# Summing the shift and scale vectors over partitions: one-column matmuls replaced by transposes and a reduction on VectorE

### What does this kernel compute?

```python
cond = jax.nn.silu(c)
for i in range(DEPTH):                                   # DEPTH = 2
    mod = (cond @ mod_w[i] + mod_b[i])[:, None, :]
    sh_m, sc_m, g_m, sh_f, sc_f, g_f = jnp.split(mod, N_MOD, axis=-1)
    h = x * (1.0 + sc_m) + sh_m
    y = attention(h) if i == 0 else short_conv(h)
    x = layer_norm(ALPHA * x + (1.0 + g_m) * y, ln_g[i, 0], ln_b[i, 0])
    h = x * (1.0 + sc_f) + sh_f
    y = jnp.square(jax.nn.relu(h @ w1[i] + b1[i])) @ w2[i] + b2[i]
    x = layer_norm(ALPHA * x + (1.0 + g_f) * y, ln_g[i, 1], ln_b[i, 1])
```

### What does the change do?

In a block of a shift or a scale, TensorE no longer multiplies the eight 128 x 128 pieces of `mod_acc` (stationary) by a column of ones. It transposes the eight pieces into two PSUM banks. VectorE then reduces each bank of 128 x 512 along the free dimension to 128 x 4 sums in SBUF, waits for them, and adds the bias as before. Blocks of gates are as they were. A block uses the banks 4 and 7, or 4 and 1 for the one among the attention heads.

```diff
+    def reduced(b):
+        return sum(not is_gate(i) for i in range(0, b + 1))
...
+        sums = sb("sums", [P, WT])
...
-        mod_ps = bank[4]
...
+        def turned_sums(b):
+            return bank[4], bank[1 if b == HEADS_BLOCK else 7]
...
+        mod_reduced = sem("mod_reduced")
...
             def write_block(b):
 
                 dve.wait_ge(mod_sums, b + 1)
+                if not is_gate(b):
+                    for i, ps in enumerate(turned_sums(b)):
+                        dve.tensor_reduce(sums[:, i * GT:(i + 1) * GT], ps[:, :].rearrange("p (m n) -> p m n", m=GT),
+                                          mybir.AxisListType.X, ALU.add).then_inc(mod_reduced, 1)
+                    dve.wait_ge(mod_reduced, 2 * reduced(b))
                 if b < QUARTERS:
                     for part, unit in ((0, SHIFT_M), (1, SCALE_M)):
                         t = unit * KT + b * GT
-                        dve.tensor_tensor(mod[:, t:t + GT], mod_ps[:, GT * part:GT * (part + 1)],
+                        dve.tensor_tensor(mod[:, t:t + GT], sums[:, GT * part:GT * (part + 1)],
                                           vec[:, V_MODB + t:V_MODB + t + GT], ALU.add).then_inc(mod_done, 1)
...
                 t = unit * KT + half * WT
-                dve.tensor_tensor(mod[:, t:t + WT], mod_ps[:, 0:WT], vec[:, V_MODB + t:V_MODB + t + WT],
+                dve.tensor_tensor(mod[:, t:t + WT], sums[:, 0:WT], vec[:, V_MODB + t:V_MODB + t + WT],
                                   ALU.add).then_inc(mod_done, 1)
...
                     for t in range(WT):
-                        ins = pe.matmul(mod_ps[:, t:t + 1], mod_acc[:, 0, t * P:(t + 1) * P], ones[:, 0:1],
-                                        start=True, stop=True)
+                        dst = turned_sums(b)[t // GT][:, t % GT * P:(t % GT + 1) * P]
+                        ins = pe.transpose(dst, mod_acc[:, 0, t * P:(t + 1) * P], ident[:])
                 ins.then_inc(mod_sums, 1)
```

### What does the profiler show before the change?

One profiled execution on the slowest core, in us unless ns is written; L12 is line 12 of the kernel. 1 busy time (PEld: TensorE's weight loads), 2 busy tenths in 40 slices (PEclk: granted clock), 3 DMA queues, 4 the chain that ended last, 5 costly groups with the idle time before them and its releaser, 6 DMA issues.

```text
span 2352.1 us, 28117 instructions
## 1 busy us (share of the span) xinstructions
PE 2259.5 (96%) x10981; PEld 1904.0 (81%) x10981; DVE 1678.0 (71%) x1671; ACT 1138.9 (48%) x1424; POOL 25.2 (1%) x55
## 2 busy tenths in 40 slices
PE   3999999989999999999999999998999999999997
PEld 3999877768888888888877888886888888888885
DVE  6888988868776776777777688776755555555556
ACT  2677454365445435435445444435544543643542
POOL 0000011000000000000000000000000000000000
PEclk7999999999999999999999999999999999999998
DMA  9999987768888888888858888875777677666662
GB/s 359 388 361 356 369 318 248 280 262 304 286 295 266 297 289 277 288 288 274 279 160 326 290 285 286 288 238 214 241 236 240 210 238 229 219 188 188 188 225 88
DMA packets 276899, 627.08 MB, mean 267 GB/s; under 512 B 18960, under 2 KB 19488, under 8 KB 274464
## 3 DMA queue, kind: packets, MB, share of 16 engines
q1 hardware_dynamic: 273536, 606.15, 75.7%
q10 hardware_dynamic: 3232, 19.15, 2.0%
HBM read 623.12 MB, written 2.10 MB: 266 GB/s over the span
## 4 chain that ended last, share of the span: by engine, by line
PE 91%; DVE 3%; ACT 2%; issue 1%; DMA 1%; POOL 0%; ACTq 0%; DVEq 0%
PE bank L1059 26%; PE bank L1061 26%; PE bank L1060 26%; PE bank L1049 3%; PE bank L1051 3%; PE bank L1052 3%; PE bank L1069 2%; PE bank L1081 1%; ACT stage L584 1%; DMA mod_raw<-in_mod_w 1%; DVE mod_acc L707 1%; DVE w_low L746 1%; PE bank L1078 1%; ACT w_high L482 0%; POOL probs L388 0%
## 5 line engine op out<-in xcount | busy, mean ns | idle before, releaser
L746 DVE TENSOR_TENSOR w_low<-raw,w_high 128x1024 fp32r<-128x1024 f32 x768 | 935.2, 1223 | 548.3 <-ACT w_high L482 547.7
L482 ACT ACTIVATE w_high<-raw 128x1024 fp32r<-128x1024 f32 x768 | 809.6, 1059 | 1066.1 <-PE bank L1061 1049.7
L1059 PE MATMUL bank<-w_high,h_high 128*128 128x512 f32 x1664 | 660.7, 397 | 25.4 <-DVE w_low L746 17.9
L1061 PE MATMUL bank<-w_high,h_low 128*128 128x512 f32 x1664 | 653.1, 392 | 0.0
L1060 PE MATMUL bank<-w_low,h_high 128*128 128x512 f32 x1664 | 652.5, 392 | 0.0
L1059 PE MATMUL bank<-w_high,hid_high 128*128 128x512 f32 x1152 | 450.1, 391 | 0.0
L1061 PE MATMUL bank<-w_high,hid_low 128*128 128x512 f32 x1152 | 448.6, 389 | 0.0
L1060 PE MATMUL bank<-w_low,hid_high 128*128 128x512 f32 x1152 | 448.5, 389 | 0.0
L707 DVE SCALAR_TENSOR_TENSOR mod_acc<-mod_raw,cond,mod_acc 128x1024 f32<-128x1024 f32 x336 | 428.8, 1280 | 11.6 <-DMA mod_raw<-in_mod_w 10.9
L1059 PEld LDWEIGHTS bank<-w_high,h_high 128*128 128x128 f32 x1664 | 315.4, 190 | 95.5 <-issue 31.8
L1061 PEld LDWEIGHTS bank<-w_high,h_low 128*128 128x128 f32 x1664 | 315.0, 189 | 66.5
(11 more groups left out here) (110 smaller groups left out, 1010.7 us busy)
## 6 DMA issues: line engine op xcount, KB each, us to landing
raw<-in_mlp_w SPq DMA_DIRECT2D x512, 512.0 KB, 4.3
mod_raw<-in_mod_w SPq DMA_DIRECT2D x384, 512.0 KB, 6.2
raw<-in_attn_w_qkv SPq DMA_DIRECT2D x96, 512.0 KB, 6.7
raw<-in_conv_w_in SPq DMA_DIRECT2D x96, 512.0 KB, 5.1
raw<-in_attn_w_o SPq DMA_DIRECT2D x32, 512.0 KB, 6.2
raw<-in_conv_w_out SPq DMA_DIRECT2D x32, 512.0 KB, 4.9
gate_row<-in_mod_b ACTq DMA_DIRECT2D x4, 1024.0 KB, 4.4
y<-in_mlp_b ACTq DMA_DIRECT2D x4, 1024.0 KB, 13.0
```

The costliest lines, as they stand in the source:

```text
L482: act.activation(w_high[:, n % SLOTS], raw[:, n % NCH], ACT.Copy).then_inc(high_done, 1)
L746: dve.tensor_tensor(w_low[:, n % SLOTS], raw[:, n % NCH], w_high[:, n % SLOTS].bitcast(F32), ALU.subtract).then_inc(raw_used, 1)
L1059: pe.matmul(dst, high[:, k, c], wh, start=k == 0, stop=False, skip_group_check=True)
L1061: return pe.matmul(dst, low[:, k, c], wh, start=False, stop=k == KT - 1, skip_group_check=True)
```

### How long did it take before?

| | before |
|---|---|
| time, median of 3 runs | 2352.86 us (2350.97 to 2353.81) |
| the profiled execution, its time | 2353.88 us |
| its span in the profile | 2352.1 us |
| mean granted TensorE clock | 0.985 |
| PE (TensorE) busy | 2259.5 us, 96% |
| DVE (VectorE) busy | 1678.0 us, 71% |
| ACT (ScalarE) busy | 1138.9 us, 48% |
| moved by DMA | 627.08 MB, mean 267 GB/s |

### What happened to the run time?

About level: a run takes 0.44% less time than it did.

The changed kernel takes 2343.22 us, the median of 6 runs (2342.19 to 2344.34), against 2354.07 us for the kernel before in the same comparison (6 runs, 2350.97 to 2356.74). The ratio is 0.9956 with a 95% interval of 0.9945 to 0.9966: 10.4 us less, between 8.0 and 12.9.

A forecast was written before the change was run, and what follows sets the result against it. TensorE was taken to bound the kernel where the change acts. Gains of 12.7 us between weight products and 0.2 at the start, less 1.5 among the heads, made 11.4 us: 2341.5 us predicted, range 2337 to 2349.

The forecast's parts named there:

- The price per sum: Each shift or scale sum gives TensorE back about 0.91 us; fourteen lie between weight products, 12.7 us in all.
- the two places charged: Reductions lie on the path twice, at 1.5 us each: before the first h and among the attention heads.
- 24 us in all: VectorE's two added reductions with their waits, about 1.5 us per block over sixteen blocks, nearly all off the path.
- 1.5 us before the first h: At the first block the reductions cost 1.5 us, against about 1.7 us from the shorter sum: net 0.2 us gained.
- 1.5 among the attention heads: At the block among the heads the reductions cost 1.5 us on the path, with nothing credited for the shorter sum.
- the 1.7 us that a shorter first sum was to give back: Before the first h, the shorter sum on TensorE saves about 1.7 us.
- those off the path: Reductions at other blocks cost no time, as VectorE is 71% busy, waited for sums and runs up to four chunks ahead.
- The other ways: Two alternative outcomes: transfers setting the early pace, about 2346 us, or VectorE delaying weights at all sixteen blocks, 2364 us.
- 2364 us forecast for that: VectorE's 1.5 us delays the next weights' low half at all sixteen blocks and TensorE waits each time: 11 us more.
- 2346 us forecast: If transfers set the pace early on, the first blocks' 5 us would not come back, giving about 2346 us.

### Why was the prediction right, and where its terms were not?

**The main cause, shown.** The change makes the kernel faster because a sum over partitions holds TensorE, which sets the pace almost everywhere, for 0.79 us in place of 1.70. The hold time goes with the number of records that the profile has for the sum. Eight f32 products left sixteen records and took 1.70 us; eight transposes leave eight and take 0.79. With the one-column products kept but given fp32r operands, they left eight records, a sum took 0.81 us and the kernel 2339.1 us against 2352.5. With the transposes written as plain f32 products with the identity, it was sixteen records, 1.70 us and 2356.0 us against 2352.5. One column or 128 made no difference.

**The price per sum was right.** The forecast took 0.91 us for each of the fourteen sums between weight products. With the change in the last eight blocks alone, these gave 7.7 us, 0.95 to 1.0 each: the 0.91 us, and a few hundredths because the products right behind a one-column sum ran a little further apart.

**VectorE's work is mostly off the path, as forecast, but of the two places charged one cost nothing and one half its charge, and two others were missed.** The forecast gave the reductions 24 us in all, of which 3.0 on the path: 1.5 us before the first h, and 1.5 among the attention heads. The two of one block take 1.3 us. The reductions' whole price was 3.6 us (1.4 to 5.6), measured with TensorE's hold time left as it was before (the identity product). Their sum was about right, their places were not:

- Before the first h, the scaled input of the Q and K products, the reductions cost nothing: from the first sum to the first weight product it was 11.86 us before and 11.84 with the reductions and the old hold time, since VectorE otherwise waits there for transfers of `mod_w` (1.43 us), which run at 387 GB/s. For the same reason the 1.7 us that a shorter first sum was to give back did not come: with it and no reductions it was still 11.86 us. In the changed kernel it was 12.23 us, but 11.84 in another kernel with the same code up to there.
- Among the heads they cost half of what was charged, 0.7 us: from the sum there to the next it was 49.0 us with the change and 48.4 with the reductions of that block and the next two left out, 50.0 and 49.3 with the old hold time, with and without reductions. And the shorter sum, which the forecast gave nothing there, gave back 0.9 us. The change gained 0.2 us among the heads, where a loss of 1.5 was forecast.
- In the output projection after the heads they cost 1.3 us twice, which the forecast had counted among those off the path. VectorE is the late engine there, and this kernel writes these two blocks two chunks and one chunk behind their sums, the others three. Its average of 71% and its wait for the sum both looked like room, but TensorE then waited for the low halves that stand behind (1.63 and 5.52 us against 0.30 and 4.21 without these reductions). No run moved the writes. With the reductions of the three blocks at the heads and in the output projection left out, the kernel took 2338.1 us, the same as with none at all (2338.5).

**The other ways did not come.** TensorE did not wait at all sixteen blocks (2364 us forecast for that): over the last eight sums, from the first MLP on, the gain was 7.4, 7.6 and 7.7 us in three kernels with the reductions and 7.7 without, so no price of theirs shows. The transfers took back the gain of the first sum alone and not that of the first blocks (2346 us forecast): the three sums among the Q and K products gave 2.8 us with DMA at about 360 GB/s.

**The time.** 2341.5 us were predicted, a gain of 0.5%, with a range of 2337 to 2349; it was 2343.2 us and a ratio of 0.9956, 10.4 us less where 11.4 were forecast. The size is the mechanism's: with shorter sums and no reductions the kernel took 2338.5 us, 14.0 less than before, and the reductions took some 3 to 5 us of that back. That it came within about 1 us is in part luck: 2.6 us in the output projection had been left out, and they were largely made up by the heads (a gain of 0.2 in place of a loss of 1.5) and by a few hundredths more at every sum.

What stays open: in the stretch that ends in the last heads, the kernels with short sums gained between 0.7 and 2.2 us for the one sum in it. The 2.2 are the change's, and 1.3 of them are the clock: behind a wait of 2.18 us its TensorE kept the upper level (granted clock 1.00 from 334 to 338 us, 0.57 in the kernel without the three blocks' reductions), and a product of 128 columns took 0.38 us there, 0.63 or 0.64 in the six other traces. What kept the clock up in that execution, and how often it happens, the runs don't say.

### What carries over to other kernels?

- Where TensorE sets the pace, price a small f32 product (a stationary tile of 128x128, up to 128 columns moving) by its records and by the start of the next product behind it, not by its columns: an f32 tile transpose, or fp32r operands where the rounding allows, halves both.
- Work moved to an engine with room on average is free only where its order has room. Look for stretches in which the pace-setter already waits for that engine: at two such waits 1.3 us put ahead came back as 1.3 us, among the heads as 0.7.
- Read the price of new work from a whole stretch between two fixed points, and check the granted clock in it. A single wait that grew by 1.2 us stood for 0.7 us, since another vanished; and 1.3 us of one profile were the clock.
- A wait of that engine ahead of the new work isn't slack if what others wait for stands behind it in its order.

### What did the runs show of the hardware?

- A plain f32 product of a 128x128 stationary tile leaves two records, and eight of them hold TensorE for 1.70 us with 1 column moving or with 128, 106 ns per record. The Trainium skill, in "TensorE: Matmul & The Clock Gate", section "LDWEIGHTS (loading the stationary operand)", puts a weight load at its columns over 1.2, in ns: 107 ns for 128 columns, as an estimate from that page of the Trainium skill. Within a sum the starts of these loads are 112 ns apart in this trace at a granted clock of 1.00, near the estimate; at 0.50, in the first sum, they are 213 ns apart, and a load's own record lasts 192 ns at 1.00.
- An f32 transpose of the same tile leaves one record, and eight hold it for 0.79 us, 99 ns each. The Trainium skill, in "TensorE: Matmul & The Clock Gate", section "Terms", calls the transpose mode four times faster for FP32; against the plain product with the identity it was 1.70 over 0.79, 2.2 times, and the measurement decides.
- A product with fp32r operands and two columns leaves one record, and eight hold it for 0.81 us.
- A `tensor_reduce` of 128x512 from PSUM to 128x4 took 0.68 us, no more than an elementwise operation of that size (0.68 us for the gate multiply, which also reads PSUM).
